# Gates as y (tanh y + 1) in chunks, the last attention begun beside its gate projection, and a convolution norm in small steps

**Profiler page.** One profiled execution on the slowest core, in us unless ns is written; L12 is line 12 of the kernel. 1 busy time (PEld: TensorE's weight loads), 2 busy tenths in 40 slices (PEclk: granted clock), 3 DMA queues, 4 the chain that ended last, 5 costly groups with the idle time before them and its releaser, 6 DMA issues.

```text
span 2240.5 us, 30393 instructions
## 1 busy us (share of the span) xinstructions
PE 2071.9 (92%) x12539; PEld 1746.3 (78%) x12539; DVE 1094.0 (49%) x1746; ACT 917.8 (41%) x1503; POOL 92.4 (4%) x157
## 2 busy tenths in 40 slices
PE   5999999999998878999999999999999996798889
PEld 4788899977886666778888887847899885587747
DVE  4426322235335784254444225344765478555652
ACT  4335322344333443153333114444654442754653
POOL 4200000000000100010000001000000000000000
PEclk8999999999999998999999999999999998799967
DMA  8433333335554423313332331212566643154201
GB/s 239 146 121 96 113 123 123 115 103 157 153 160 144 139 82 97 86 57 96 102 94 82 102 99 37 74 51 76 146 184 176 195 133 90 43 124 114 85 10 38
DMA packets 397225, 246.74 MB, mean 110 GB/s; under 512 B 28199, under 2 KB 393237, under 8 KB 397088
## 3 DMA queue, kind: packets, MB, share of 16 engines
q1 hardware_dynamic: 390672, 228.46, 35.2%
q0 software_dynamic: 6096, 16.14, 2.1%
q10 hardware_dynamic: 320, 0.20, 0.0%
HBM read 239.50 MB, written 5.24 MB: 109 GB/s over the span
## 4 chain that ended last, share of the span: by engine, by line
PE 79%; DVE 11%; ACT 5%; DMA 3%; issue 2%; POOL 0%; SPq 0%; DVEq 0%; ACTq 0%; POOLq 0%
PE bank L398 18%; PE bank L399 17%; PE bank L400 17%; PE bank L453 4%; PE bank L454 3%; PE bank L455 3%; DVE t L1793 2%; DVE t L365 2%; DMA t<-in_ada_w 2%; PE bank L1084 1%; PE bank L570 1%; PE bank L571 1%; PE bank L966 1%; PE bank L1939 1%; DVE t L1848 1%
## 5 line engine op out<-in xcount | busy, mean ns | idle before, releaser
L398 PE MATMUL bank<-t,t 128*128 128x512 f32 (+1 forms) x2308 | 807.5, 350 | 26.2 <-DVE t L621 12.2
L399 PE MATMUL bank<-t,t 128*128 128x512 f32 (+1 forms) x2308 | 787.7, 341 | 0.0
L400 PE MATMUL bank<-t,t 128*128 128x512 f32 (+1 forms) x2308 | 787.4, 341 | 0.0
L365 DVE TENSOR_TENSOR t<-t,t 128x1024 fp32r<-128x1024 f32 (+3 forms) x454 | 524.7, 1174 | 536.6 <-ACT t L356 536.4
L356 ACT ACTIVATE t<-t 128x1024 fp32r<-128x1024 f32 (+3 forms) x454 | 458.6, 1017 | 581.6 <-PE bank L400 389.3
L398 PEld LDWEIGHTS bank<-t,t 128*128 128x128 f32 x2308 | 442.7, 192 | 93.9 <-issue 34.8
L399 PEld LDWEIGHTS bank<-t,t 128*128 128x128 f32 x2308 | 443.4, 192 | 49.4 <-issue 2.9
L400 PEld LDWEIGHTS bank<-t,t 128*128 128x128 f32 x2308 | 442.7, 192 | 48.5
L453 PE MATMUL bank<-t,t 128*128 128x256 f32 (+1 forms) x672 | 194.0, 289 | 7.6 <-DVE t L712 3.6
L454 PE MATMUL bank<-t,t 128*128 128x256 f32 (+1 forms) x672 | 191.7, 285 | 0.0
L455 PE MATMUL bank<-t,t 128*128 128x256 f32 (+1 forms) x672 | 191.6, 285 | 0.0
(11 more groups left out here) (304 smaller groups left out, 1838.9 us busy)
## 6 DMA issues: line engine op xcount, KB each, us to landing
t<-in_ada_w SPq DMA_DIRECT2D x96, 512.0 KB, 5.0
t<-in_ffn_w_in SPq DMA_DIRECT2D x88, 512.0 KB, 3.9
t<-in_m_w_v SPq DMA_DIRECT2D x32, 512.0 KB, 3.5
t<-in_m_w_qk SPq DMA_DIRECT2D x32, 512.0 KB, 4.0
t<-in_ffn_w_out SPq DMA_DIRECT2D x32, 512.0 KB, 4.2
t<-in_e_w_in SPq DMA_DIRECT2D x28, 512.0 KB, 3.8
t<-in_o_w_in SPq DMA_DIRECT2D x18, 512.0 KB, 3.9
t<-in_m_w_og SPq DMA_DIRECT2D x16, 512.0 KB, 4.6
```

Source lines behind the costliest of these rows:

```text
L365: e.tensor_tensor(wlo[n % SPLIT][:, 0:m], raw[n % RAW][:, 0:m], whi[n % SPLIT][:, 0:m].bitcast(F32), ALU.subtract).then_inc(s["w_split"], 1)
L398: e.matmul(o, wh[:, k, :], hi(kk), start=kk == 0, stop=False, skip_group_check=True)
L399: e.matmul(o, wh[:, k, :], lo(kk), start=False, stop=False, skip_group_check=True)
L400: t = e.matmul(o, wl[:, k, :], hi(kk), start=False, stop=kk == K - 1, skip_group_check=True)
```

**Old kernel.**

| | value |
|---|---|
| time, median of 3 | 2230.21 us |
| the profiled execution's own time | 2242.3 us |
| its span | 2240.5 us |
| granted TensorE clock, mean | 0.947 |
| TensorE matmul busy | 2071.9 us (92%) |
| VectorE busy | 1094.0 us (49%) |
| ScalarE busy | 917.8 us (41%) |
| chain that ended last | PE 79%; DVE 11%; ACT 5%; DMA 3%; issue 2% |

**Task.**

```python
# even layer: 7 projections of width 512
u_val, u_gate, z_a, q_b, k_b, v_b, z_b = split(rmsnorm(x) @ e_w_in)
h = u_val * sigmoid(u_gate)
y_a = silu(layernorm(causal_depthwise_conv31(h))) * silu(z_a)
y_b = attention(rmsnorm(q_b), rmsnorm(k_b), v_b, alibi) * silu(z_b)
x = x + concat(y_a, y_b) @ w_out[0]

# odd layer
q_c, kc_, vc_, ks_, vs_, kw_, vw_, g_c, z_c, q_d, k_d, v_d, z_d = split(rmsnorm(x) @ o_w_in)
g = sigmoid(g_c)
o_c = g[0] * attend_compressed + g[1] * attend_selected + g[2] * attend_window
y_c = o_c * silu(z_c)
y_d = windowed_attention_with_sink(q_d, k_d, v_d) * silu(z_d)
out = x + concat(y_c, y_d) @ w_out[1]
```

**Change tried.** Each gate of the second block (z_a, z_b, z_d, z_c) is made chunk by chunk as its bank fills: ScalarE writes y = z/2 and tanh y, VectorE forms (tanh y + 1) y, which is z sigmoid(z). The convolution's gate is made the same way, its factor one half folded into the norm's gain and bias once at the start. The convolution's norm becomes twelve small steps, taken in turn with the steps of heads b from the beginning of ezb, two steps to a chunk. Heads c are queued behind heads d (with one idle step between), and ozc takes five steps to a chunk in place of three. The close of a head pair waits for its own gate chunk.

```diff
+            n = col["a_ln_g_2"]
+            assert col["a_ln_b_2"] == n + 4
+            e.tensor_scalar(PAR[:, n:n + 8], PAR[:, n:n + 8], 0.5, None, ALU.mult).then_inc(s["par_scaled"], 1)
...
+                    e.wait_ge(s["z_silu"], SILU[{"b": 1, "d": 3, "c": 4}[kind]] + i + 1)
                     e.wait_ge(s["hd_mix"], x["u"] + 1)
...
-        def act_sigmoid(e, n, z, sig, came=None):
-            if came:
-                wait_emptied(e, came)
-            if n:
-                e.wait_ge(s["z_silu"], n)
-            e.activation(sig[:], z[:], ACT.Sigmoid).then_inc(s["sig"], 1)
-
-        def dve_silu(e, n, z, sig):
-            e.wait_ge(s["sig"], n + 1)
-            e.tensor_tensor(z[:], z[:], sig[:], ALU.mult).then_inc(s["z_silu"], 1)
+        SILU = [0, 4, 8, 9, 13]
+        TANHED = {0: (ZA, SIG), 1: (ZB, SIG), 3: (ZD, ZS), 4: (ZC, ZS)}
+        def act_gate(e, n, st, m, ps):
+            z, th = TANHED[n]
+            if n == 0:
+                wait_emptied(e, ("eu", m))
+            elif n == 3:
+                e.wait_ge(s["z_silu"], SILU[3])
+            else:
+                e.wait_ge(s["z_silu"], SILU[n - 1] + m + 1)
+            e.activation(z[:, m, :], ps[:, 0:TC], ACT.Copy, scale=0.5)
+            t = e.activation(th[:, m, :], ps[:, 0:TC], ACT.Tanh, scale=0.5)
+            empties(t, (st, m))
+        def dve_gate(e, n, st, m):
+            z, th = TANHED[n]
+            wait_emptied(e, (st, m))
+            e.scalar_tensor_tensor(out=z[:, m, :], in0=th[:, m, :], scalar=1.0, in1=z[:, m, :], op0=ALU.add, op1=ALU.mult
+                                   ).then_inc(s["z_silu"], 1)
...
-            pe_layer_norm(e, 4, SIG, TC)
+            yield
+            yield
+            yield
+            for c in range(4):
+                pe_squares(e, CONV_RMS, c, ZS[:, c, :], TC)
+            yield
+            yield
+            pe_spread(e, CONV_RMS, TC)
             yield from idle(6)
         def act_conformer(e):
-            act_layer_norm(e, 4, TC, 512, CY, SIG, MUB[:], RSB[:, 0:TC])
+            yield
+            e.wait_ge(s["mean_pe"], 5)
+            empties(e.activation(MUB[:], held(("mean", 4))[:, 0:TC], ACT.Copy, scale=1.0 / 512), ("mean", 4))
+            yield
+            for c in range(4):
+                e.wait_ge(s["ln_centre"], sum(LN_N[:4]) + c + 1)
+                act_square(e, CONV_RMS, c, ZS[:, c, :], CY[:, c, :])
+            yield
+            yield
+            act_sqrt(e, CONV_RMS, TC)
+            yield
+            yield
+            act_spread(e, CONV_RMS, TC, RSB[:, 0:TC])
             yield
             for c in range(4):
                 act_layer_norm_out(e, 4, c, CY, CY, lambda c: pc("a_ln_b_2", c), lambda c: pc("a_ln_g_2", c))
-                if c % 2:
-                    yield
+            yield
             e.wait_ge(s["ln_out"], sum(LN_N))
-            act_sigmoid(e, 2, CY, SIG)
+            e.wait_ge(s["z_silu"], SILU[2])
+            e.activation(SIG[:], CY[:], ACT.Tanh).then_inc(s["sig"], 1)
+            yield
             yield
             for c in range(4):
                 e.wait_ge(s["ya"], c + 1)
                 e.activation(YH[:, c, :], CY[:, c, :], ACT.Copy).then_inc(s["ya_hi"], 1)
-                if c % 2:
-                    yield
+            yield
         def dve_conformer(e):
-            dve_layer_norm(e, 4, TC, 512, CY, MUB[:])
+            yield
+            wait_emptied(e, ("mean", 4))
+            for c in range(4):
+                e.tensor_tensor(CY[:, c, :], CY[:, c, :], MUB[:], ALU.subtract).then_inc(s["ln_centre"], 1)
+            yield
+            yield
+            yield
+            dve_root(e, CONV_RMS, 512, TC)
+            yield
             yield
             for c in range(4):
                 dve_layer_norm_out(e, 4, c, CY, RSB[:, 0:TC])
-                if c % 2:
-                    yield
-            dve_silu(e, 2, CY, SIG)
-            yield
-            e.wait_ge(s["z_silu"], 3)
+            yield
+            yield
+            e.wait_ge(s["sig"], 1)
+            e.scalar_tensor_tensor(out=CY[:], in0=SIG[:], scalar=1.0, in1=CY[:], op0=ALU.add, op1=ALU.mult
+                                   ).then_inc(s["z_silu"], 1)
+            yield
+            e.wait_ge(s["z_silu"], SILU[3])
             for c in range(4):
                 e.tensor_tensor(CY[:, c, :], CY[:, c, :], ZA[:, c, :], ALU.mult).then_inc(s["ya"], 1)
+            yield
             for c in range(4):
                 e.wait_ge(s["ya_hi"], c + 1)
                 e.tensor_tensor(YL[:, c, :], CY[:, c, :], YH[:, c, :].bitcast(F32), ALU.subtract).then_inc(s["ya_lo"], 1)
-                if c % 2:
-                    yield
+            yield
+            yield
...
-            pe_side.queue.append(pe_heads(e, "b"))
-            pe_fm(e, "ezb", w, 8, cols(3072, 4), hb_hi, hb_lo, TC, beside=1)
-            pe_side.queue[-1:] = [both(pe_side.queue[-1], pe_conformer(e))]
+            pe_side.queue.append(both(pe_heads(e, "b"), pe_conformer(e)))
+            pe_fm(e, "ezb", w, 8, cols(3072, 4), hb_hi, hb_lo, TC, beside=2)
             pe_side.flush()
...
-            pe_side.queue.append(both(pe_heads(e, "d"), pe_compressed_scores(e)))
+            pe_side.queue += [both(pe_heads(e, "d"), pe_compressed_scores(e)), idle(1), pe_heads(e, "c")]
             pe_fm(e, "ozd", w, 8, cols(2584, 4), hb_hi, hb_lo, TC, beside=2)
-            pe_fm(e, "ozc", w, 8, cols(1304, 4), hb_hi, hb_lo, TC, beside=3)
-            pe_side.flush()
-            pe_side.queue.append(pe_heads(e, "c"))
+            pe_fm(e, "ozc", w, 8, cols(1304, 4), hb_hi, hb_lo, TC, beside=5)
             pe_side.flush()
...
-            act_fm(e, "eza", C4, lambda m, ps: copies(e, "eza", lambda m: ZA[:, m, :])(m, ps[:, 0:TC]), beside=4)
-            act_sigmoid(e, 0, ZA, SIG, ("eza", 3))
-            act_side.queue.append(act_heads(e, "b"))
-            act_fm(e, "ezb", C4, lambda m, ps: copies(e, "ezb", lambda m: ZB[:, m, :])(m, ps[:, 0:TC]), beside=1)
-            act_sigmoid(e, 1, ZB, SIG, ("ezb", 3))
-            act_side.queue[-1:] = [both(act_side.queue[-1], act_conformer(e))]
+            act_fm(e, "eza", C4, lambda m, ps: act_gate(e, 0, "eza", m, ps), beside=4)
+            act_side.queue.append(both(act_heads(e, "b"), act_conformer(e)))
+            act_fm(e, "ezb", C4, lambda m, ps: act_gate(e, 1, "ezb", m, ps), beside=2)
             act_side.flush()
...
-            act_side.queue.append(both(act_heads(e, "d"), act_compressed_scores(e)))
-            act_fm(e, "ozd", C4, lambda m, ps: copies(e, "ozd", lambda m: ZD[:, m, :])(m, ps[:, 0:TC]), beside=2)
-            act_sigmoid(e, 3, ZD, ZS, ("ozd", 3))
-            act_fm(e, "ozc", C4, lambda m, ps: copies(e, "ozc", lambda m: ZC[:, m, :])(m, ps[:, 0:TC]), beside=3)
-            act_side.flush()
-            act_sigmoid(e, 4, ZC, ZS, ("ozc", 3))
-            act_side.queue.append(act_heads(e, "c"))
+            act_side.queue += [both(act_heads(e, "d"), act_compressed_scores(e)), idle(1), act_heads(e, "c")]
+            act_fm(e, "ozd", C4, lambda m, ps: act_gate(e, 3, "ozd", m, ps), beside=2)
+            act_fm(e, "ozc", C4, lambda m, ps: act_gate(e, 4, "ozc", m, ps), beside=5)
             act_side.flush()
...
-            dve_fm(e, "eza", C4, None, beside=4)
-            dve_silu(e, 0, ZA, SIG)
-            dve_side.queue.append(dve_heads(e, "b"))
-            dve_fm(e, "ezb", C4, None, beside=1)
-            dve_silu(e, 1, ZB, SIG)
+            dve_fm(e, "eza", C4, None, beside=4, after=lambda m: dve_gate(e, 0, "eza", m - 1) if m else None)
+            dve_gate(e, 0, "eza", 3)
             dve_side.finish_along()
-            dve_side.queue[-1:] = [both(dve_side.queue[-1], dve_conformer(e))]
+            dve_side.queue.append(both(dve_heads(e, "b"), dve_conformer(e)))
+            dve_fm(e, "ezb", C4, None, beside=2, after=lambda m: dve_gate(e, 1, "ezb", m - 1) if m else None)
+            dve_gate(e, 1, "ezb", 3)
             dve_side.flush()
...
-            dve_side.queue.append(both(dve_heads(e, "d"), dve_compressed_scores(e)))
-            dve_fm(e, "ozd", C4, None, beside=2)
-            dve_silu(e, 3, ZD, ZS)
-            dve_fm(e, "ozc", C4, None, beside=3)
-            dve_side.flush()
-            dve_silu(e, 4, ZC, ZS)
-            dve_side.queue.append(dve_heads(e, "c"))
+            dve_side.queue += [both(dve_heads(e, "d"), dve_compressed_scores(e)), idle(1), dve_heads(e, "c")]
+            dve_fm(e, "ozd", C4, None, beside=2, after=lambda m: dve_gate(e, 3, "ozd", m - 1) if m else None)
+            dve_gate(e, 3, "ozd", 3)
+            dve_fm(e, "ozc", C4, None, beside=5, after=lambda m: dve_gate(e, 4, "ozc", m - 1) if m else None)
+            dve_gate(e, 4, "ozc", 3)
             dve_side.flush()
```

**Effect.** New time over old: 0.9892, so faster.

The kernel after took 2205.3 us (median of four runs, 2204.53 to 2210.69) against 2231.14 us (median of four, 2226.97 to 2233.02) of the kernel before: a ratio of 0.9892, 95% interval 0.9871 to 0.9913. By the ratio that is 24.1 us less, by the medians 25.8 us.

A forecast was written before the change was run, and what follows sets the result against it. It took TensorE, where attention heads run without the projection stream, to be bound by waits in a chain, not by throughput. Terms 8 + 10 - 3 = 15 us less gave 2215 us, range 2204 to 2223.

The forecast's parts named there:

- 8 us from the even layer's heads: Even layer's attention: gate table loads and convolution norm waits together; about 39 us less eight steps of 31 us, 8 us gained.
- 10 us from the odd layer: Odd layer: 7 us for the wait at the fourth gate, plus 4 us for the third gate, minus 1 us.
- minus 3 us for table loads beside the first gate: Beside the first gate: tanh among the head norms' square roots adds table loads, an estimated 3 us lost.
- 3.88 us at a granted clock of 0.51: A steady step in the last attention, from 2147.89 to 2151.77; flushed head steps were taken to stay near this.
- the few cheap steps that it moves: Beginning the last attention beside the projection moves only three or four cheap starting steps and removes the wait at 2135.59.
- 4 us for the third gate: Odd layer, among the d heads: the third gate has a stall like the fourth's, about 4 us to gain.
- 7 us for the fourth and the start: Odd layer: last attention reaches its steady step about 7 us after the fourth gate's table load and sigmoid start; 7 us gained.
- less 1: Odd layer: 1 us taken off the gain for a fuller stream.
- waits of TensorE of 6.0 and of 6.7 us: Convolution norm among the even heads: TensorE waits for its squares and the heads' ScalarE work; small steps should hide most.
- Tanh needs no table of its own beside exp: Chunked gates: tanh assumed to share exp's table, from the Trainium skill; no run had shown it yet.
- the strongest way to a slower kernel (2242 us): If tanh needs its own table, twelve chunk gates bring up to 24 loads, 31 us; 2242 us; chance of slower 0.04.

**Why the forecast had the right sign and too small a size.**

The forecast was 15 us less, in three terms: 8 us from the even layer's heads, 10 us from the odd layer, minus 3 us for table loads beside the first gate. Measured were 24.1 us by the ratio (25.8 by the medians); in the profiles 4.5 us of it lie in the even layer and 21.5 us in the odd one. The time of 2205.3 us fell into the range of 2204 to 2223 us, but that was luck, for it did so by an effect that was no term of the sum: with the late beginning of the last attention put back alone, and the rest of the change kept, the kernel took 2225.7 us, above the range.

**The main cause is TensorE's clock in the last attention.** Before, TensorE was idle for most of 10 us (busy for 3.28 of them) where that attention (heads c, 16 units of score, softmax and mix) began, with no projection beside it; the granted clock fell from 1.00 to 0.50 there and stayed down to the attention's end, so that its 16 units took 61.8 us from the first exp to the last. With the beginning put beside the matmuls of the gate projection the clock stayed at 1.00 and the same units took 46.0 us. These 15.8 us are almost three quarters of the odd layer's 21.5. Four runs bear it out from both sides. With only the late beginning put back in the kernel after, the clock fell and the units took 61.8 us again (2225.7 us in all). With a stall of 5.0 us put in their midst the clock fell there and the stall cost 14.4 us. With the kernel before given nothing but dummy matmuls all through that attention, the clock stayed at 1.00, the units took 46.5 us and the time fell to 2217.6 us. With dummy matmuls at its beginning alone the clock held until a pause of 1.25 us in mid-attention and fell behind it: 54.8 us, 2226.3 us in all. A fifth, with sigmoid for tanh in the odd layer but the early beginning kept, agrees: its clock fell for 6.8 us in the attention's first units, came back while the projection still ran, and the units took 48.7 us.

By the Trainium skill ("TensorE: Matmul & The Clock Gate", Part 1: The HAM clock gate) the lower clock is the default, which activity releases and idleness brings back. The runs agree in part: long idle stretches (6.72 us before, 4.76 us at the stall) are followed by a fall, and a projection stream brings 1.00 back. They also show a fall behind a pause of 1.25 us, and an attention in which TensorE counts as busy for 5.00 of every 5 us and the clock stays at 0.50.

**The step that failed** took the steady unit of the last attention, 3.88 us at a granted clock of 0.51, for a constant of the stretch, and so priced the early beginning by the few cheap steps that it moves. The change brought the unit down to 3.05 us: at the upper clock the round of the softmax between VectorE and ScalarE bounds it, at the lower one its own matmuls. The 3.88 us was also misread. It is the shorter of two kinds of unit; the other has two more matmuls and takes 4.92 us, and the mean of the last twelve is 4.39 us. By 3.88 us in each of these twelve the clock would be worth 10.0 us instead of 15.8. The row that gave the clock showed one level only, and the forecast did not ask what TensorE had done ahead of the fall.

**The waits of the odd layer were over-counted.** The forecast had 4 us for the third gate and 7 us for the fourth and the start, less 1. No row that it names shows the 4 or the 7. The trace before bears both out as waits: the exps of heads d come 9.29 us apart across the third gate (2104.91 to 2114.20) and 3.5 to 5.0 us elsewhere, and TensorE is idle for 6.72 us behind the fourth. As gains they were too large. The tanh gates by chunks bring 3.3 us (the odd layer of the kernel with the late start against that of before), and with the early beginning the first exp comes 2.2 us sooner behind the gates' table load (54.9 against 57.1 us): 5.5 us, where 10 were forecast. 3.3, 2.2 and 15.8 make the 21.5 but for 0.2. Here two errors went against each other: 4.5 us too much for the waits and nothing for the clock's 15.8.

**The even layer was right in sum and wrong in its parts.** Forecast were 8 less 3, so 5 us; 4.5 us were measured between the two traces, and every kernel with that layer shows it (183.4 to 183.7 against 187.8 to 188.3 us). But the first exp of its heads comes 138.9 us behind the first block's last table load before and 138.6 us after, so the start of these heads did not suffer: beside the first gate there are five loads where two were before, and the three more cost nothing on balance. The timeline of ScalarE after:

```profile
1869.86 1.28 ACT L2088 ACT_TABLE_LOAD   x1
...
1872.50 1.28 ACT L1845 ACT_TABLE_LOAD   x1
...
1883.81 1.28 ACT L2088 ACT_TABLE_LOAD   x1
...
1886.97 1.28 ACT L1845 ACT_TABLE_LOAD   x1
...
1893.11 1.28 ACT L2088 ACT_TABLE_LOAD   x1
```

ScalarE was idle ahead of the gate's chunks (8.90 us before the second, 4.0 and 4.2 us before the first and third), and VectorE's convolution (line 1796) holds the largest share of the chain there, 37% from 1845 to 1901. And the norm in small steps with the second gate gave 4.2 us (49.3 to 45.1 us from the first exp to the last table load), not 8. The forecast had set waits of TensorE of 6.0 and of 6.7 us both down to this norm. The 6.7 us lay at the last attention's start (2136.21 to 2142.93), and the 6.0 us (1923.96 to 1929.96) in good part in the second gate's sigmoid and table loads, which the forecast had already named. A wait for the norm is left, 4.0 us for VectorE's root, and the clock falls with it. Busy time by stretch, before and then after:

```profile
1912.00:1928.00 16.00, 11.96 (x78) 9.62 (x76) 8.19 (x21) 13.03 (x30) 0.00 (x0) 1.00 0.40 110
1929.00:1961.00 32.00, 23.36 (x79) 13.49 (x79) 16.99 (x52) 20.07 (x50) 0.00 (x0) 0.50 0.00 1
```

```profile
1901.00:1923.00 22.00, 17.59 (x126) 13.99 (x125) 11.56 (x32) 13.10 (x38) 0.00 (x0) 1.00 0.26 73
1924.00:1946.00 22.00, 17.70 (x54) 9.95 (x53) 14.13 (x44) 15.29 (x41) 0.00 (x0) 0.50 0.00 1
```

So these heads spend some 22 us at the lower clock where it was 33 us, and part of the 4.2 us may be clock as well: that was not separated. Whether filling would help them as it did the last attention was not tried.

**Tanh needs no table of its own beside exp**, as the forecast took it, and the strongest way to a slower kernel (2242 us) did not come. The timeline of ScalarE after, at a gate chunk among the heads:

```profile
2118.71 0.38 ACT L2088 ACTIVATE t<-bank 128x256 f32<-128x256 f32 x1
2119.32 0.40 ACT L1964 ACTIVATE t<-t,t 128x128 f32<-128x128 f32 x1 [0.23 <-DVE t L2024]
```

The Trainium skill ("ScalarE: Activation LUTs", Table sets) lists tanh in exp's set; this trace agrees: a tanh (line 2088) is followed by an exp (line 1964) and no load. What loads at the gates' chunks would have cost is measured for the odd layer: with sigmoid in its eight chunks the kernel took 2217.7 us, 12.4 us more than with tanh, about half of the gain. The same in the even layer's four chunks was not run.

**What stays open**: what it takes to keep the clock. In the kernel after, the last attention went over pauses of 0.70 and 1.01 us without a fall, and a projection with other heads beside it over one of 1.30 us (2111.62 to 2112.92); in the kernel before with its gap filled the clock fell behind one of 1.25 us, and with sigmoid in the odd layer it fell when the longest pause of the last 10 us was 0.97 us. So the length of a pause alone does not tell. The four runs of the kernel after have mean clocks of 0.965 to 0.967, those of the kernel with the gap filled 0.953 to 0.962: the first seems to keep its clock in the last attention each time and the second does not, though only one execution of each was traced.

**What to carry to other kernels.**

Where a loop of small matmuls runs without a stream beside it, read its granted clock and ask what the same loop would take at the other level, and which engine would bound it then; a row measured at the lower clock is no constant. Start such a loop while a dense stream still runs, so that its pipeline fills under the stream's matmuls: moving a few cheap steps was worth 18 us here, 15.8 of them in steps that were not moved. If no stream is at hand, dummy matmuls in the loop's own slack did nearly the same here (13.8 us by the medians, 17 by the ratio); they had to go on through the loop, since filling only the gap ahead of it gave 5.5 us. Gates that are cut into chunks among exps should use a function that the timeline shows without a load between.

**What the runs showed of the hardware that was not expected.**

The clock stayed at 0.50 for 55 us (2145 to 2200) in which TensorE counted as busy for 5.00 of every 5 us, and the same loop stayed at 1.00 for 30 us (2130 to 2160) in which it counted as busy for 4.0 to 4.6 of 5. Without a stream beside it this loop never rose from the lower clock in any of the runs; from the upper one it fell midway in two of them, at a stall and behind a pause of 1.25 us. So two kernels with equal matmuls there differed by 15.8 us, and a stall of 5.0 us cost 14.4 us, almost three times itself. And from the start of a table load to that of the instruction behind it there are 1.29 us (2083.81 to 2085.10), with nothing more in the trace.
